# Pairing the own-token products of a decoder layer: one 256-column matmul, one copy and one addition where there were two

### What does this kernel compute?

```python
h_n = rmsnorm(h, norm_mix_g[l]);  proj = h_n @ w_in[l]          # q, k, v of head groups A and B
o_a = dilated_window_attention(rope(qnorm(q_a)), rope(knorm(k_a)), v_a)
o_b = stick_breaking_attention(q_b, k_b, v_b)
mixed = concatenate([rmsnorm(o_a, g_dil), rmsnorm(o_b, g_sb)]); h = h + mixed @ w_out[l]
h_n = rmsnorm(h, norm_mem_g[l])
h = h + memory_cross_attention(h_n, mem_n, w_q_mem, w_kv_mem, g_q, g_k, w_o_mem)   # 4 heads, 256 memory tokens
h_n = rmsnorm(h, norm_ffn_g[l]);  h = h + peer_ffn(h_n, w_q_peer, sub_keys, u, v)
```

### What was edited?

`PEER0` to `PEER3` are reordered in HBM so that a pair's halves with the same a lie side by side in the ring, as those of OUT0 and OUT1 did already. `project_pair` then takes 128 columns of both units with one matmul of 256 columns into one bank; it waits for both loads, and adds two to `w_used` at its end. The O_MEM product does the same with its own two column halves. One copy (`take_pair`, L945) or one addition (L1256, L1306) of 256 columns stands in place of two of 128, and `turn_sums` waits once for both parts.

```diff
-ORDER += [(u, a) for u in (Q_MEM, V_MEM, O_MEM, PEER0, PEER1, PEER2, PEER3) for a in range(2)]
+ORDER += [(u, a) for u in (Q_MEM, V_MEM, O_MEM) for a in range(2)]
+ORDER += [(u + i, a) for u in (PEER0, PEER2) for a in range(2) for i in range(2)]
...
+            def project_pair(u, a, b, first, last):
+
+                n = PLACE[u, a]
+                assert PLACE[u + 1, a] == n + 1 and n % WSLOTS + 1 < WSLOTS
+                for i in range(2):
+                    pe.wait_ge(w_loaded[(n + i) % WSLOTS], 16 * ((n + i) // WSLOTS + 1))
+                both = room[:, n % WSLOTS * WHALF:][:, 0:2 * WHALF].rearrange("p (u k n) -> p u k n", u=2, k=4)
+                for k in range(4):
+                    for c in range(QUADS):
+                        ins = pe.matmul(ps[c * OWN:(c + 1) * OWN, b, 0:2 * P].rearrange("p (u n) -> p u n", u=2),
+                                        turned[:, 4 * a + k, :], both[:, :, k, c * P:(c + 1) * P],
+                                        start=(first and k == 0), stop=(last and k == 3))
+                ins.then_inc(w_used, 2)
...
             def turn_sums(b, taken_):
 
+                pe.wait_ge(taken_, 1)
                 for n in range(2):
-                    pe.wait_ge(taken_[n], 1)
                     turn_part(out_parts[:, n, :], b + n).then_inc(own_turned, 1)
...
-            for u in (OUT0, OUT1):
-                project_own(u, 1, STICK_BANK[u], True, True)
+            project_pair(OUT0, 1, STICK_BANK, True, True)
...
-            for u in (OUT0, OUT1):
-                project_own(u, 0, BANK_OF[u], True, True)
-            turn_sums(2, (taken[OUT0], taken[OUT1]))
+            project_pair(OUT0, 0, BANK_OF[OUT0], True, True)
+            turn_sums(2, taken[OUT0])
...
-            for n in range(2):
-                for a in range(2):
-                    i = PLACE[O_MEM, a]
-                    for k in range(2):
-                        for c in range(QUADS):
-                            ins = pe.matmul(ps[c * OWN:(c + 1) * OWN, 2 + n, 0:P], own_mem[:, 2 * a + k, :],
-                                            raw_of(i)[:, 2 * k + n, c * P:(c + 1) * P],
-                                            start=(a == 0 and k == 0), stop=(a == 1 and k == 1))
-                    if n == 1:
-                        ins.then_inc(w_used, 1)
-                if n == 0:
-                    ins.then_inc(m_added, 1)
-            turn_sums(0, (taken[O_MEM], mem_added))
+            for a in range(2):
+                i = PLACE[O_MEM, a]
+                for k in range(2):
+                    for c in range(QUADS):
+                        ins = pe.matmul(ps[c * OWN:(c + 1) * OWN, 2, 0:2 * P].rearrange("p (n j) -> p n j", n=2),
+                                        own_mem[:, 2 * a + k, :], raw_of(i)[:, 2 * k:2 * k + 2, c * P:(c + 1) * P],
+                                        start=(a == 0 and k == 0), stop=(a == 1 and k == 1))
+                ins.then_inc(w_used, 1)
+            turn_sums(0, taken[O_MEM])
...
-                project_own(PEER0, a, BANK_OF[PEER0], a == 0, a == 1)
-            project_own_unit(PEER1)
+                project_pair(PEER0, a, BANK_OF[PEER0], a == 0, a == 1)
...
-            project_own_unit(PEER2)
-            project_own_unit(PEER3)
+            for a in range(2):
+                project_pair(PEER2, a, BANK_OF[PEER2], a == 0, a == 1)
...
+            def take_pair(u):
+                act.wait_ge(w_used, w_done(u + 1))
+                act.activation(parts_sb.rearrange("p n c -> p (n c)"), ps[:, BANK_OF[u], 0:2 * P], ACT.Copy).then_inc(taken[u], 1)
...
-            for n, u in enumerate((OUT0, OUT1)):
-                dve.wait_ge(behind_taken, n + 1)
-                dve.wait_ge(w_used, PLACE[u, 0] + 1)
-                dve.scalar_tensor_tensor(out_parts[:, n, :], ps[:, BANK_OF[u], 0:P], root_of[:, 13:14], out_parts[:, n, :],
-                                         ALU.mult, ALU.add).then_inc(taken[u], 1)
+            dve.wait_ge(behind_taken, 1)
+            dve.wait_ge(w_used, PLACE[OUT1, 0] + 1)
+            both_parts = out_parts.rearrange("p n c -> p (n c)")
+            dve.scalar_tensor_tensor(both_parts, ps[:, BANK_OF[OUT0], 0:2 * P], root_of[:, 13:14], both_parts,
+                                     ALU.mult, ALU.add).then_inc(taken[OUT0], 1)
...
-            dve.wait_ge(m_added, 1)
-            dve.tensor_tensor(out_parts[:, 0, :], ps[:, 2, 0:P], out_parts[:, 0, :], ALU.add).then_inc(taken[O_MEM], 1)
             dve.wait_ge(w_used, w_done(O_MEM))
-            dve.tensor_tensor(out_parts[:, 1, :], ps[:, 3, 0:P], out_parts[:, 1, :], ALU.add).then_inc(mem_added, 1)
+            dve.tensor_tensor(both_parts, ps[:, 2, 0:2 * P], both_parts, ALU.add).then_inc(taken[O_MEM], 1)
```

More of the change, by code:

```diff
@@ L272, in hybrid_layer @@
         ident_ready, pads_ready = sem("ident_ready"), sem("pads_ready")
-        h_turned_ready, mem_added = sem("h_turned_ready"), sem("mem_added")
-        m_added, m_mix_turned, m_mix_ready = sem("m_added"), sem("m_mix_turned"), sem("m_mix_ready")
+        h_turned_ready = sem("h_turned_ready")
+        m_mix_turned, m_mix_ready = sem("m_mix_turned"), sem("m_mix_ready")
         b_mixed, a_mixed, pxb_ready, pxa_ready = sem("b_mixed"), sem("a_mixed"), sem("pxb_ready"), sem("pxa_ready")
@@ L342, in pair_sums @@
                                         src[:, 1, b:b + m].unsqueeze(1).broadcast_to([P, n, m]), ALU.add)
-        PART_OF = {Q_B: 0, V_B: 0, V_A: 1, Q_MEM: 0, PEER0: 0, PEER1: 1, PEER2: 0, PEER3: 1}
-        BANK_OF = {Q_B: 4, Q_A: 5, V_B: 4, V_A: 1, OUT0: 1, OUT1: 5, Q_MEM: 0, PEER0: 6, PEER1: 7, PEER2: 1, PEER3: 2}
-        STICK_BANK = {OUT0: 4, OUT1: 0}
+        PART_OF = {Q_B: 0, V_B: 0, V_A: 1, Q_MEM: 0}
+        BANK_OF = {Q_B: 4, Q_A: 5, V_B: 4, V_A: 1, OUT0: 1, Q_MEM: 0, PEER0: 6, PEER2: 1}
+        STICK_BANK = 4
         MEM_BANK = (6, 0)
@@ L725, in peer_queries @@
             def peer_queries(n):
-                pe.wait_ge(taken[PEER0 + n], 1)
+                pe.wait_ge(taken[PEER0 + n // 2 * 2], 1)
                 if n >= 2:
@@ L942, in _ @@
             act.wait_ge(o_scaled, 1)
-            for n, u in enumerate((OUT0, OUT1)):
-                act.wait_ge(w_used, PLACE[u, 1] + 1)
-                act.activation(out_parts[:, n, :], ps[:, STICK_BANK[u], 0:P], ACT.Copy,
-                               scale=root_of[:, 12:13]).then_inc(behind_taken, 1)
+            act.wait_ge(w_used, PLACE[OUT1, 1] + 1)
+            act.activation(out_parts.rearrange("p n c -> p (n c)"), ps[:, STICK_BANK, 0:2 * P], ACT.Copy,
+                           scale=root_of[:, 12:13]).then_inc(behind_taken, 1)
             take_mix(V_A, 0, a_mixed, pxa, pxa_ready)
@@ L978, in take_queries @@
                                ACT.Copy).then_inc(qp_ready, 1)
-            take_part(PEER0)
-            take_part(PEER1)
+            take_pair(PEER0)
             take_queries(0)
@@ L1000, in _ @@
             squares(h, 15, D, h_rooted, squared)
-            take_part(PEER2)
-            take_part(PEER3)
+            take_pair(PEER2)
             take_queries(2)
```

### What does the profiler show before the change?

The page is one execution under the profiler, slowest core; times in us unless marked ns, Lnnn a source line. Parts: engine busy times, 40 slices in busy tenths (PEclk is TensorE's granted clock), DMA queues, the critical chain, the costliest instruction groups (busy, mean ns, idle before and its releaser), DMA issues.

```text
span 234.8 us, 4276 instructions; the slowest of 8 cores (226.5 to 234.8 us)
## 1 busy us (share of the span) xinstructions
PE 145.3 (62%) x1710; PEld 109.1 (46%) x1710; DVE 128.5 (55%) x433; ACT 67.4 (29%) x170; POOL 48.2 (21%) x52
## 2 busy tenths in 40 slices
PE   7599999998999996589989032302350606050444
PEld 7489888885777875278868011101120202020200
DVE  0298866488184415421219759989644434344650
ACT  4660688656726430301011382020000000000000
POOL 3100000000000000000006234334444234457700
PEclk9979999999998888758888655655665565556565
DMA  6999999999999999995993999999999999999991
GB/s 185 279 330 334 326 347 332 350 336 336 288 311 368 332 324 345 335 327 158 290 310 120 289 325 335 325 339 343 329 343 335 336 341 345 345 336 329 334 321 36
DMA packets 11476, 72.50 MB, mean 309 GB/s; under 512 B 1344, under 2 KB 1600, under 8 KB 3776
## 3 DMA queue, kind: packets, MB, share of 16 engines
q1 hardware_dynamic: 6176, 38.61, 50.5%
q0 software_dynamic: 5184, 33.56, 42.5%
q10 hardware_dynamic: 96, 0.07, 0.1%
HBM read 72.10 MB, written 0.13 MB: 308 GB/s over the span
## 4 chain that ended last, share of the span: by engine, by line
PE 33%; DMA 28%; DVE 22%; ACT 7%; issue 6%; POOL 1%; SPq 1%; POOLq 0%; DVEq 0%; ACTq 0%
DMA room<-uv_rows,expert_i 20%; PE ps L513 6%; PE ps L525 5%; PE ps L454 5%; PE ps L465 5%; DMA room<-uv_rows,halved_i 5%; DVE room L1410 4%; DMA room<-weights 4%; DVE junk L1356 3%; PE ps L686 2%; PE ps L765 2%; ACT w_hi L832 2%; POOL room L437 1%; DVE ring_lo L1071 1%; PE ps L712 1%
## 5 line engine op out<-in xcount | busy, mean ns | idle before, releaser
L765 PE MATMUL ps<-room,k_memt 128*32 128x256 f32 x256 | 28.9, 619 | 64.3 <-DVE k_memt L1420 60.7
L1410 DVE SCALAR_TENSOR_TENSOR room<-room,mem_rows 128x1024 f32<-128x1024 f32 x32 | 38.5, 1223 | 29.7 <-DMA room<-uv_rows,expert_i 29.1
L765 PEld LDWEIGHTS ps<-room,k_memt 128*32 128x32 f32 x256 | 10.6, 163 | 82.2 <-DVE k_memt L1420 65.9
L430 POOL DMA_INDIRECT room<-uv_rows,expert_i x28 | 34.4, 1229 | 48.8 <-DMA room<-uv_rows,expert_i 33.1
L340 POOL TENSOR_TENSOR stage<-stage 128x4 f32<-128x4 f32 x1 | 0.2, 198 | 114.7 <-DVE stage L1339 114.7
L525 PE MATMUL ps<-room,turned 128*32 128x128 f32 x576 | 20.8, 299 | 2.9 <-issue 2.5
L1018 ACT ACTIVATE acts<-dots 128x4 f32<-128x4 f32 (+1 forms) x9 | 1.9, 207 | 70.4 <-DVE room L1410 70.4
L525 PEld LDWEIGHTS ps<-room,turned 128*32 128x32 f32 x576 | 17.7, 120 | 5.0 <-issue 4.1
L1071 DVE TENSOR_TENSOR ring_lo<-room,w_hi 128x2048 fp32r<-128x2048 f32 x6 | 13.7, 2288 | 8.4 <-ACT w_hi L832 8.4
L465 PE MATMUL ps<-stage,x_rows 128*128 128x256 f32 x64 | 16.3, 413 | 1.2 <-ACT room L811 1.2
L465 PEld LDWEIGHTS ps<-stage,x_rows 128*128 128x128 f32 x64 | 12.9, 206 | 4.2 <-ACT room L811 2.0
(11 more groups left out here) (209 smaller groups left out, 257.3 us busy)
## 6 DMA issues: line engine op xcount, KB each, us to landing
room<-weights SPq DMA_DIRECT2D x31, 1024.0 KB, 15.5
x_rows<-x SPq DMA_DIRECT2D x2, 512.0 KB, 4.5
room<-weights SPq DMA_DIRECT2D x2, 512.0 KB, 9.7
mem_rows<-mem SPq DMA_DIRECT2D x1, 1024.0 KB, 24.0
stage<-keys SPq DMA_DIRECT2D x1, 1024.0 KB, 14.4
const<-consts SPq DMA_DIRECT2D x1, 619.0 KB, 25.3
normed<-x SPq DMA_DIRECT2D x4, 128.0 KB, 9.7
gain_row<-ffn_gain_row SPq DMA_DIRECT2D x1, 512.0 KB, 12.9
```

Of the source, the lines that this page charges most:

```text
L430: pool.indirect_dma_start(out=place, out_offset=None, in_=uv_rows, in_offset=bass.IndirectOffsetOnAxis(ap=expert_i[:, j // TOPK, j % TOPK: ...
L765: ins = pe.matmul(ps[q * OWN:(q + 1) * OWN, 5, 0:FQ], spread[:, j, :], gathered[j % GSLOTS][:, D + q * FQ:][:, 0:FQ], start=(j == 0), stop ...
L1410: dve.scalar_tensor_tensor(row, row, 1.0, x_rep, ALU.mult, ALU.mult, accum_out=dots[:, j:j + 1]).then_inc(dots_done, 1)
```

### How fast was the old version?

| | |
|---|---|
| median of 3 runs | 238.19 us (236.83 to 242.46) |
| the profiled execution | 236.63 us |
| its span, slowest core (core 1) | 234.8 us |
| spans of the eight cores | 226.5 to 234.8 us |
| busy: PE, DVE, ACT, POOL | 145.3, 128.5, 67.4, 48.2 us |
| moved by DMA | 72.50 MB, mean 309 GB/s |

### What was predicted before the run?

Bound: a chain up to the first gather plus fixed transfer time. Core 1: -2.10 - 1.29 + 0.67 + 0.40 + 0.40 = -1.92 us; taken as 2.3 off 238.19, 235.9 us; forecast's own range 234.0 to 237.2, overall 233.0 to 239.3.

### Did it help?

Run time went down by 1.2%.

The changed kernel takes 235.69 us (median of 20 executions; 234.2 to 241.09) against 238.81 (236.83 to 245.35) for the kernel before, measured beside it: a ratio of 0.9877, 95% interval 0.9852 to 0.9902. The profiled execution took 235.16 us, its slowest core 232.8. Over 16 executions after and 20 of the kernel before (those measured beside experiments 5 to 8), the mean span of all cores fell from 233.2 to 231.5 us and that of the slowest from 236.7 to 233.4: a good half of the gain (1.7 us) is common to all cores, the rest (1.6) is that the cores now lie closer together.

The account below looks back on a forecast made before the run.

Parts of the forecast that it names:

- The cause of the gaps: TensorE's "issue" gaps in OUT a = 0 and PEER0/PEER1 are instruction blocks arriving late, after fetches of 5.9 and 6.5 us.
- Rival 1: First block still late inside Q_MEM, gaps stay and only overlap is lost; all gaps kept: +1.47, 239.7 us; chance 0.20.
- That the gap went for good: First boundary moves to record 11 of Q_MEM, needed 7.4 us after being asked for, against a 5.9 us fetch.
- The two gaps' sizes: On core 1, removing the gaps saves 2.10 us in the OUT a = 0 halves and 1.29 us at PEER0/PEER1.
- The products: Half as many matmuls, each twice as wide, take as long: 0 taken, at best 1.1 us saved, at worst 0.2 lost.
- The OUT handover: After OUT a = 0, the wide addition waits for the pair's end, so Q_MEM starts later: +0.67 us, bounds 0.5 to 0.8.
- O_MEM and PEER0: Lost overlap behind O_MEM and behind the PEER0/PEER1 products: +0.4 us each, bounds 0.3 to 0.6 and 0.2 to 0.5.
- The transfers: Waiting for two loads costs a pair nothing: OUT and PEER0/PEER1 weights are several microseconds early; 0 us.
- rival 2: Transfers set the end anyway: the chain ends earlier but gathers queue behind PEER2's and PEER3's loads; 238.2 us; chance 0.10.
- Which cores gain: Core 1 gains 1.92 us and stays slowest, core 6 gains 5.4, every other core at least as much as core 1.
- rival 3: Cores with long gaps set the time in most executions, so the gain is core 6's 5.4 us: 232.8 us; chance 0.12.

Follow-up runs that it names:

- experiment 5: Kernel before, nothing paired: 4 of 9 keep_warm matmuls at the start removed, 38 useless one-column matmuls added (136 instructions more); 237.52 us, ratio 0.995.
- experiment 6: Changed kernel, products still paired, but the copies and additions behind them split again into two of 128 columns; 236.0 us, ratio 0.99.
- experiment 7: Changed kernel with only 32 of 2048 columns of the last weight half loaded, 1 MB left out; 234.77 us, ratio 0.9852.
- experiment 8: Kernel before with only 32 of 2048 columns of the last weight half loaded; 238.55 us, ratio 1.0009.
- experiment 4: Kernel before with only the OUT a = 1 product paired, its two copies left as they were; 237.56 us, ratio 0.9949.
- experiment 1: Kernel before with 24 useless one-column matmuls (96 instructions) at the start, nothing paired; 239.28 us, ratio 1.0013.
- experiment 2: Kernel before with 12 useless one-column matmuls (48 instructions) at the start; 242.51 us, ratio 1.0178.
- experiment 3: Changed kernel, every pair kept, with 28 useless one-column matmuls (112 instructions) at the start; 242.9 us, ratio 1.0185.
- experiment 9: Kernel before, nothing paired: 20 useless one-column matmuls at the start, 13 at the values' last mixing step, five later keep_warm matmuls removed; 234.26 us, ratio 0.9838.
- experiment 10: Changed kernel with 39 useless one-column matmuls at the start, 13 in the mixing stage, 7 keep_warm matmuls fewer (180 instructions more); 235.36 us, ratio 0.9881.
- experiment 11: Changed kernel measured again, beside the unpaired kernel with useless matmuls on one chip; 235.34 us, ratio 0.9872.
- experiment 12: Unpaired kernel with useless matmuls and five keep_warm matmuls removed, measured again beside the changed kernel on one chip; 234.81 us, ratio 0.9864.

### Why the prediction came out as it did

The predicted 235.9 us and -1.0% stand against 235.69 us and -1.2%, and the range of the forecast held. That the times agree within 0.2 us is in part luck: the forecast took 2.3 us from a median of 238.19, of three executions, and the measured median is 3.1 us under one of 238.81. And not all of its steps held.

**The cause of the gaps: right.** They are block boundaries in TensorE's list. Experiment 4 moved them by 32 MATMUL records, to the very record; experiments 1, 2, 3, 5, 9 and 10 moved them to other stages, and with them the time went from 234.3 to 242.9 us. Experiment 3 has every pair and not the gain, experiment 9 the gain and not one pair. That what is waited for is the fetch of instructions is read from the place in the list, the count and the packets; no view shows the wait itself. The Trainium skill ("Runtime: NRT & Kernel Launch", Instruction fetch mechanics) has the crossing of a block as mostly hidden: of the twelve or so crossings of the kernel before, most show no gap, and two cost 0.4 to 3.5 us each ahead of the first gather, on every core; so the trace agrees for most crossings and not for these two. Rival 1 falls, as the changed kernel has no gap ahead of the first gather.

**That the gap went for good: closer than forecast.** The prediction gave the first block 7.4 us and its fetch 5.9, from core 1 alone. Counted in the same way (an estimate, from the entry into the block before to the record behind the gap), the fetches at the first place of the kernel before took 6.0 to 7.3 us over the eight cores, those at the gaps over 0.3 us that experiments 1 to 5 have up to the scores, 3.8 to 8.6; and in the changed kernel the block is needed 7.0 us after that entry. So the fetch has no fixed length, and the margin of 1.5 us was none on the worst core. That no core had a gap there, in this trace, in that of experiment 6 or in that of experiment 11, is in part luck.

**The two gaps' sizes: right at equal clock.** For core 1 the prediction had -2.10 for the OUT halves. The pair took 1.93 us there against 4.41, 2.48 less, of which 0.38 is the clock (granted 1.00, the 2.4 GHz level, now and 0.81 then: 1.93 us against 2.31). The PEER0 stretch took 3.91 us against 5.70, 1.79 less, of which 0.50 is the clock, and 1.29 is what was predicted.

**The products: right.** 32 records of 256 columns take 1.93 us and 64 of 128 take 1.95 or 1.96.

**The OUT handover: mis-sized.** The prediction had the first `gained` step at E + 1.05, E being the pair's end, and a cost of 0.67. It is at 88.25 = E + 1.33, and Q_MEM at E + 2.00, because the 1.28 us scaling of `k_memt` on VectorE ends only behind E; in the kernel before it lay under the gap. But that is not the pair's doing: in the unpaired kernel of experiment 9, Q_MEM begins at 90.17, 1.84 behind its product's end (86.38 + 1.95), behind the same scaling. The pair itself costs 0.16 of it; the other 0.8 to what core 6 had before (Q_MEM 1.05 behind the product's end) is a part of the gap's gain that VectorE takes back.

**O_MEM and PEER0: right.** PEER0 was forecast 1.63 behind the O_MEM product's end and begins 1.59 behind it (110.56 - 108.97). Its last copy of turned queries was forecast 1.44 behind the PEER0 pair and ends 1.3 behind it; the scores end at 117.78, 2.00 behind the pair, against 1.70 for the unpaired kernel of experiment 9. Against gapless unpaired kernels the three pairs on the path cost 0.16 at OUT, 0.46 at O_MEM (1.59 against 1.13 on core 5 of experiment 1) and 0.30 at PEER0, 0.9 us of the chain, and return nothing but the shorter list: it is this that moved the boundaries.

**The transfers: the step that failed.** "A pair waits for two loads: those of OUT and PEER0/PEER1 are in several microseconds early, as the low DMA share from 108 us shows". That share was a product of the gaps. With the gaps gone, the DMA share from 108 to 120 us is 0.98 or more on all eight cores, core 6 waits 1.36 us for PEER0's second half, and every core waits for weights in the PEER2 pair, by 0.4 to 5.0 us. The other seven cores had their PEER0 weights in time, and the waits in the PEER2 pair do not hold VectorE up: after the scores of the first four heads it waits for no result of TensorE up to 150 us, on any core. The step that went before, that a microsecond won on the chain comes off the end as long as DMA time is unused, holds for late gathers and fades for early ones (0.9 us above 121 us and about 0.5 below, experiments 11 and 12). The prediction had the transfers as rival 2, all or nothing; it is in between. Of the 1.7 us by which experiment 12's gathers lead, the end keeps 0.5.

**Which cores gain: wrong.** I had every core gain at least what core 1 does (1.9 us), core 6 5.4, and core 1 stay the slowest; in the trace after it is core 6. By the first gathers core 1 gained 4.0, core 6 4.0, core 2 0.5, and core 4 lost 2.5. These are differences of two single executions. 1.1 of core 1's 4.0 us are there before the OUT product begins (86.12 against 87.25), the granted clock there being 0.81 from 72 us on in the trace before and 1.00 in the one after; core 4, whose span was 226.5 us in the trace before, has a mean span 0.3 us below that of all cores on two chips (16 and 20 executions of the kernel before) and 2.0 below on a third (9 executions), so it was early there by more than is usual. The mean of the first gathers gained 2.0 us. That the slowest core gains more than the mean (3.3 against 1.7) was the idea of rival 3. It is half right: the gaps differ between cores, and without them the cores lie closer together.

What stays open: why the fetches differ so between cores (0.4 to 2.0 us of gap at the second place), what the 1.2 us of experiment 4 are, and whether the pairs cost anything at the end of the kernel; the chain says 0.9 us, the measured difference is 0.5 with intervals wider than that.

### What carries over to other kernels?

Where a profile shows "issue" inside a run of matmuls, at the same record on every core, count the instructions: if the distances are multiples of the block that the instruction queue's packets give, a shorter or longer list moves the gap, and any edit of that engine's code is judged together with where it puts the boundaries. Before costing an edit to such a list, count every boundary from the first instruction on, the early ones too, and set the time of the block ahead of each against the fetch. And an idle resource beside a gap (here the DMA engines, and VectorE's scaling under it) is idle because of the gap: it isn't spare once the gap goes.

### What did the hardware show that I had not expected?

- Useless instructions moved the time of a 238 us kernel over more than 8 us, from 234.26 (33 one-column matmuls added in two places, five warming matmuls removed) to 242.9 us (28 added at the start of the changed kernel).
- A stretch that uses up a block of instructions in some 2 us was held for up to 5.27 us at its boundary (experiment 1), so a block of some 0.016 MB (0.18 MB in 11 packets) takes over 7 us from the entry into the one before it, if it is asked for there. The wait is seen; the moment of asking is an estimate, worked out from the order of the records.
- Gaps inside PEER2 and PEER3 come in crumbs: core 6 of the kernel before has six pauses of 0.3 to 0.5 us from 126.4 to 130.1 us, one to three records between them. VectorE waits for none of them.
- Doubling a matmul's columns from 128 to 256 and halving their number changed nothing beyond 0.03 us in 1.96.
